# Value weights taken in blocks of 128 input channels, each split once, for own values, carried state and sample values

**Profile.** One profiled execution on the slowest core, in us unless ns is written; L12 is line 12 of the kernel. 1 busy time (PEld: TensorE's weight loads), 2 busy tenths in 40 slices (PEclk: granted clock), 3 DMA queues, 4 the chain that ended last, 5 costly groups with the idle time before them and its releaser, 6 DMA issues.

```text
span 395.0 us, 6426 instructions; the slowest of 8 cores (392.5 to 395.0 us)
## 1 busy us (share of the span) xinstructions
PE 373.3 (95%) x2641; PEld 352.5 (89%) x2641; DVE 241.6 (61%) x399; ACT 202.0 (51%) x267; POOL 86.8 (22%) x52
## 2 busy tenths in 40 slices
PE   0899999999999999999999999999988999999993
PEld 0688999999999999999999999988866688899993
DVE  5769685757766849495769495782664480154213
ACT  4695672289662398632696912888262332210031
POOL 0000214201722003612005500465623410000000
PEclk9999999999999999999999999999998999999997
DMA  7992245215335132353152092911287549599601
GB/s 181 330 318 81 108 137 196 65 45 174 106 86 194 55 61 115 106 144 136 56 172 104 7 273 78 289 69 38 61 224 190 187 129 320 158 316 327 251 2 56
DMA packets 21246, 58.70 MB, mean 149 GB/s; under 512 B 2432, under 2 KB 7424, under 8 KB 21216
## 3 DMA queue, kind: packets, MB, share of 16 engines
q1 hardware_dynamic: 21216, 58.28, 47.3%
HBM read 56.63 MB, written 1.64 MB: 148 GB/s over the span
## 4 chain that ended last, share of the span: by engine, by line
PE 71%; ACT 13%; issue 6%; DVE 4%; DMA 3%; POOL 1%; SPq 0%; POOLq 0%; DVEq 0%; ACTq 0%
PE ps L532 25%; PE ps L500 13%; PE ps L501 12%; PE ps L502 12%; PE ps L787 4%; DMA xraw<-in_x_prefix 3%; DVE ti L1394 2%; ACT L998 1%; PE ps L584 1%; POOL rowhl L474 1%; ACT whi L875 1%; ACT xcs L962 1%; ACT L972 1%; DVE ti L1386 1%; ACT tr L979 1%
## 5 line engine op out<-in xcount | busy, mean ns | idle before, releaser
L500 PE MATMUL ps<-xa,whi 128*128 128x344 f32 x288 | 93.2, 324 | 0.9 <-DVE wlo L1244 0.9
L502 PE MATMUL ps<-xa,wlo 128*128 128x344 f32 x288 | 91.9, 319 | 0.0
L501 PE MATMUL ps<-xa,whi 128*128 128x344 f32 x288 | 91.9, 319 | 0.0
L532 PE MATMUL ps<-xn,raw 128*128 128x136 f32 x640 | 77.3, 279 | 0.6 <-ACT pads L1042 0.6
L532 PEld LDWEIGHTS ps<-xn,raw 128*128 128x128 f32 x640 | 76.2, 190 | 1.0 <-ACT pads L1042 0.9
L500 PEld LDWEIGHTS ps<-xa,whi 128*128 128x128 f32 x288 | 54.2, 188 | 1.8 <-DVE wlo L1244 1.4
L501 PEld LDWEIGHTS ps<-xa,whi 128*128 128x128 f32 x288 | 54.1, 188 | 0.2 <-issue 0.2
L502 PEld LDWEIGHTS ps<-xa,wlo 128*128 128x128 f32 x288 | 54.1, 188 | 0.0
L450 POOL TENSOR_TENSOR wlo<-raw,whi 128x1024 fp32r<-128x1024 f32 x10 | 26.5, 2651 | 114.3 <-ACT whi L875 114.3
L1358 DVE SCALAR_TENSOR_TENSOR xc<-xbuf,vec,xc 128x1024 f32<-128x1024 f32 (+1 forms) x48 | 35.8, 815 | 0.0
L500 PE MATMUL ps<-xa,rowhl 128*128 128x512 f32 x56 | 24.0, 428 | 3.9 <-POOL rowhl L474 3.2
(11 more groups left out here) (241 smaller groups left out, 685.7 us busy)
## 6 DMA issues: line engine op xcount, KB each, us to landing
raw<-in_w_tiles SPq DMA_DIRECT2D x72, 512.0 KB, 7.4
lraw<-in_w_tiles SPq DMA_DIRECT2D x16, 512.0 KB, 7.6
xraw<-in_x_prefix SPq DMA_DIRECT2D x4, 896.0 KB, 14.1
rowraw<-in_x_rows SPq DMA_DIRECT2D x14, 256.0 KB, 4.4
graw<-in_w_gates SPq DMA_DIRECT2D x8, 128.0 KB, 3.4
xraw<-in_x_own SPq DMA_DIRECT2D x1, 544.0 KB, 6.1
xf<-in_x_own SPq DMA_DIRECT2D x1, 544.0 KB, 6.6
out_y<-xf SPq DMA_DIRECT2D x2, 272.0 KB, 2.7
```

Source lines behind the costliest of these rows:

```text
L500: pe.matmul(dst, wh, mh, start=first, stop=False)
L501: pe.matmul(dst, wh, ml, start=False, stop=False)
L502: return pe.matmul(dst, wl, mh, start=False, stop=last)
L532: ins = pe.matmul(ps[:, bank, c0:c0 + OWN], w[:, k, :], operand[:, k, :], start=k == 0, stop=k == KT - 1)
```

**Timings so far.**

| | before |
|---|---|
| median of 3 runs | 398.58 us (397.99 to 411.49) |
| the profiled execution's own time | 396.8 us |
| its span, slowest core (all cores) | 395.0 us (392.5 to 395.0) |
| PE busy | 373.3 us, 95% |
| DVE, ACT, POOL busy | 241.6, 202.0, 86.8 us |
| HBM read | 56.63 MB |
| PE busy in 245 to 345 us | 95.7 of 100 us |

**Task.**

```python
proj = jnp.einsum('btd,dn->btn', rms_norm(x, norm_g), w_in)
x_lru, z_lru, q, k, v, z_gla, a_lo, gate_logits = jnp.split(proj, IN_SPLITS, axis=-1)
...
def step(S, inp):                       # gated linear attention, one chunk
    qc, kc, vc, gc = inp
    b = jnp.cumsum(gc, axis=2)
    ...
    o = (jnp.einsum('bhts,bhsv->bhtv', att, vc)
         + jnp.einsum('bhtd,bhdv->bhtv', qc * jnp.exp(b), S))
    S_new = (jnp.exp(b_last[:, :, 0, :])[..., None] * S
             + jnp.einsum('bhsd,bhsv->bhdv', kc * jnp.exp(b_last - b), vc))
...
merged = g_a * y_a + g_b * y_b          # y_a: recurrent branch, y_b: attention branch
out = x + jnp.einsum('btd,de->bte', merged, w_out)
```

**Patch.**

- The value weights come as eight 512 KB blocks of 128 input x 1,024 output channels, once. ScalarE takes the high part of each; GpSimd (blocks 0 and 1) or VectorE (the rest) the low part.
- `unit(k)` serves three sums with block k: 128 own tokens as rows against all 1,024 value channels (6 matmuls of 512 columns, fp32r), the four heads' state (12 matmuls of 256 columns, fp32r), and the 8 sample tokens (4 float32 matmuls of 256 columns).
- `v_tile`, the transposes of values and `state` are gone. M is stored as high (ScalarE) and low (VectorE) part, and its second half has PSUM banks of its own.
- The items of M follow one another without value tiles between them. In the last head, `z7` moves behind `x7`, and ScalarE's, VectorE's and GpSimd's work is reordered; VectorE takes over the high parts of seven of the key tiles.
- `ya` 0 to 2 stand together behind the units.

```diff
--- before.py
+++ after.py
-    JOBS += [f"K{_h}", f"z{_a}", f"zg{_a}", f"x{_a}", f"ga{_a}", f"gb{_a}", f"z{_b}", f"x{_b}", f"zg{_b}", f"ga{_b}", f"gb{_b}"]
+    JOBS += [f"K{_h}", f"z{_a}", f"zg{_a}", f"x{_a}", f"ga{_a}", f"gb{_a}"]
+    JOBS += [f"z{_b}", f"x{_b}"] if _h < HEADS - 1 else [f"x{_b}", f"z{_b}"]
+    JOBS += [f"zg{_b}", f"ga{_b}", f"gb{_b}"]
...
+        def m_hi(c):
+            return xa[:, 8 + c, 512:1024]
+
+        def m_lo(c):
+            return xa[:, 4 + c, 512:1024] if c < KT // 2 else xa[:, c, 0:512]
+
+        vv = xf[:, 0:2, 512:1024]
...
         def m_bank(c):
-            return 4 + (c + 1) % 4
-
-        def m_stored(c):
-
-            return s["m_act" if c % 2 == 0 else "m_dve"], c // 2 + 1
+
+            return 4 + (c + 1) % 4 if c < KT // 2 else c - KT // 2
+
+        def unit_split(k):
+
+            return whi[:, k % HL].rearrange("p a b -> p (a b)"), wlo[:, k % HL].rearrange("p a b -> p (a b)")
+
+        def unit_raw(k):
+            return tile_at(N_V + k).rearrange("p a b -> p (a b)")
+
+        def y_bank(i):
+
+            return (6, 7, 0, 1)[i % 4]
 
...
-            for m in range(N_V, N_V + VT):
-                load(m)
             for j in range(2, len(M_ITEMS)):
...
                     sp.dma_start(masks[:, :], t["level_masks"]).then_inc(s["mask_in"], 16)
-                if j >= PT:
-                    load(N_V + VT + j - PT)
-            load(N_V + VT + PT)
+                if j >= 4:
+                    load(N_V + j - 4)
             sp.wait_ge(s["m_done"], 2)
             sp.dma_start(st0[:, :, :], t["state_gla"]).then_inc(s["st0_in"], 16)
-            for m in range(N_V + VT + PT + 1, N_YB):
+            for m in range(N_V + len(M_ITEMS) - 4, N_YB):
                 load(m)
...
-                else:
-                    keys_lo(0)
-                    rows_lo(0)
-                gates_lo(2 * h + 1)
+                    gates_lo(2 * h + 1)
+            keys_lo(0)
+            gates_lo(KT - 1)
+            rows_lo(0)
             keys_lo(1)
-            for j in range(1, len(M_ITEMS)):
+            rows_lo(1)
+            for j in range(2, PT):
+                keys_lo(j)
                 rows_lo(j)
-                if j < PT - 1:
-                    keys_lo(j + 1)
-
+
+            def values_lo(k):
+                pool.wait_ge(s["v_hi"], k + 1)
+                hi, lo = unit_split(k)
+                pool.tensor_tensor(lo, unit_raw(k), hi.bitcast(F32), ALU.subtract).then_inc(s["v_lo"], 1)
+
+            rows_lo(PT)
+            pool.wait_ge(s["xn_hi"], 1)
+            pool.wait_ge(s["job_done"], N_V)
+            pool.tensor_tensor(xnl[:, :, 0:CHUNK], xn[:, :, 0:CHUNK], xnh[:, :, :].bitcast(F32), ALU.subtract).then_inc(s["xn_lo"], 1)
+            rows_lo(PT + 1)
+            rows_lo(PT + 2)
+            values_lo(0)
+            rows_lo(PT + 3)
+            rows_lo(PT + 4)
+            values_lo(1)
+            rows_lo(PT + 5)
+            rows_lo(PT + 6)
...
-                if h > 0:
+                if 0 < h < HEADS - 1:
                     z_tile(i1)
                 all_tokens(f"x{i1}", 2 * i0)
                 if h == 0:
@@ -658,26 +672,23 @@
                 else:
                     pe.wait_ge(s["r_tanh"], i0)
                 gate(i0, 1, B)
-                if h == 0:
+                if h in (0, HEADS - 1):
                     z_tile(i1)
                 zg_tile(i1)
                 if h == HEADS - 1:
+                    pe.wait_ge(s["i_tanh"], i0 + 1)
+                    gate(i0, 0, B)
                     pe.wait_ge(s["x_out"], 2 * KT)
                     transpose_keys(h, A)
-                ga_tile(i1)
-                pe.wait_ge(s["i_tanh"], i0 + 1)
-                gate(i0, 0, B)
+                    ga_tile(i1)
+                else:
+                    ga_tile(i1)
+                    pe.wait_ge(s["i_tanh"], i0 + 1)
+                    gate(i0, 0, B)
                 gb_tile(i1)
...
-            def v_tile(j):
-                if j == 0:
-                    pe.wait_ge(s["r_tanh"], KT - 1)
-                elif j % 2 == 0:
-                    pe.wait_ge(s["v_ok"], j // 2)
-                own_product(N_V + j, 3, j % 2 * OWN, xn)
...
-            v_tile(0)
-            v_tile(1)
-            m_item(0)
             pe.wait_ge(s["kT_out"], HEADS)
             gate(KT - 1, 1, A)
-            v_tile(2)
-            v_tile(3)
-            m_item(1)
+            m_item(0)
             pe.wait_ge(s["i_tanh"], KT)
             gate(KT - 1, 0, A)
-            v_tile(4)
-            v_tile(5)
-            m_item(2)
-            m_item(3)
-            v_tile(6)
-            v_tile(7)
-            m_item(4)
-            m_item(5)
-            pe.wait_ge(s["r_tanh"], KT)
-            pe.wait_ge(s["v_ok"], 4)
-            turn(lambda j: vT[:, j, 0:CHUNK], CHUNK, VT, s["vtr_done"], 0)
-            m_item(6)
-            pe.wait_ge(s["vv_ok"], 1)
-            for d in range(2):
-                ins = pe.transpose(ps[:, 0, d * P:(d + 1) * P], vTs[:, d], ident[:, :])
-            ins.then_inc(s["vtr_done"], 1)
-            for j in range(PT, 2 * PT):
+            for j in range(1, 2 * PT):
                 m_item(j)
-                if j >= PT + 2:
-                    if (j - PT) % 2 == 0:
-                        level((j - PT) // 2 - 1)
+                if j == 2 * PT - 3:
+                    level(0)
+                if j == 2 * PT - 2:
+                    level(1)
+
+            def unit(k):
+
+                pe.wait_ge(s["v_lo"], k + 1)
+                if k == 0:
+                    pe.wait_ge(s["xn_lo"], 1)
+                    pe.wait_ge(s["m_lo"], 4)
+                vh, vl = unit_split(k)
+                for g in range(2):
+                    cols = slice(512 * g, 512 * (g + 1))
+                    product(ps[:, 4 + g, :], xnh[:, k, :], xnl[:, k, 0:CHUNK], vh[:, cols], vl[:, cols], k == 0, k == KT - 1)
+                pe.wait_ge(s["m_lo"], max(6, k + 1))
+                for h in range(HEADS):
+                    cols, keys = slice(DV * h, DV * (h + 1)), slice(DK * h, DK * (h + 1))
+                    product(ps[:, h // 2, h % 2 * DV:(h % 2 + 1) * DV], m_hi(k)[:, keys], m_lo(k)[:, keys], vh[:, cols], vl[:, cols],
+                            k == 0 and h % 2 == 0, k == KT - 1, skip=True)
+                if k == 0:
+                    pe.wait_ge(s["m_lo"], 7)
+                for h in range(HEADS):
+                    ins = pe.matmul(ps[QUAD * h:QUAD * h + SLEN, 2, 0:DV], xn[:, k, CHUNK:OWN], unit_raw(k)[:, DV * h:DV * (h + 1)],
+                                    start=k == 0, stop=k == KT - 1)
+                ins.then_inc(s["job_done"], 1)
 
...
                 else:
-                    pe.wait_ge(s["vv_ok"], 3)
+                    pe.wait_ge(s["lev_kept"], KEPT[LV - 1])
                     pe.wait_ge(s["hz_ok"], KT)
-                own_product(ya_tile(i), i % 2, 0, zs)
-
-            def state(h):
-                n = state_tile(2 * h)
-                slot = slot_of(n)
-                both = raw[:, slot:slot + 2] if slot < 8 else lraw[:, slot - 8:slot - 6]
-                pe.wait_ge(*landed(n))
-                pe.wait_ge(*landed(n + 1))
-                pe.wait_ge(*m_stored(KT - 2))
-                pe.wait_ge(*m_stored(KT - 1))
-                for k in range(KT):
-                    ins = pe.matmul(ps[:, m_bank(h), 0:DV], mf(k)[:, h * DK:(h + 1) * DK], both[:, :, k, :], start=k == 0, stop=k == KT - 1)
-                ins.then_inc(s["job_done"], 2)
-
-            ya(0)
-            ya(1)
-            level(LV - 1)
-            pe.wait_ge(s["r_tanh"], KT)
-            for h in range(3):
-                state(h)
-            pe.wait_ge(s["kt_ok"], 1)
-            pe.wait_ge(s["lev_kept"], KEPT[LV - 1])
-            turn(lambda h: ktb[:, h, 0:CHUNK], CHUNK, HEADS, s["ktr_done"], 3)
-            state(3)
+                own_product(N_YA + i, 6 + i % 2, 0, zs)
+
+            for k in range(KT):
+                unit(k)
+                if k == 0:
+                    level(2)
+                if k == 2:
+                    level(3)
+                if k == 5:
+                    pe.wait_ge(s["kt_ok"], 1)
+                    pe.wait_ge(s["m_lo"], KT)
+                    for h in range(HEADS):
+                        ins = pe.transpose(ps[:, 3, h * P:(h + 1) * P], ktb[:, h, 0:CHUNK], ident[:, :])
+                    ins.then_inc(s["ktr_done"], 1)
             pe.wait_ge(s["ktT_ok"], 1)
             pe.transpose(ps[:, 3, 0:P], ktbs, ident[:, :]).then_inc(s["ktr_done"], 1)
-            ya(2)
+            for i in range(3):
+                ya(i)
 
...
-                act.activation(dst, src, ACT.Copy).then_inc(s["vv_ok"], 1)
+                act.activation(m_hi(c), ps[:, m_bank(c), :], ACT.Copy, scale=vec[:, c, R_NG:R_NG + 1]).then_inc(s["m_hi"], 1)
+
+            def values_hi(k):
+                act.wait_ge(*landed(N_V + k))
```

(219 more changed lines are left out.)

61 lines of the change are left out of this document (23 added, 38 removed).

**After the run.** Change in run time: +4.7%.

The changed kernel takes 416.6 us (median of 4 runs, 415.38 to 417.04) against 398.28 us: 1.0471 times the time before, 95% interval 1.0447 to 1.0495. It is slower by 18.3 us by these two medians, and by 18.8 us by the ratio, which leaves out one run of the kernel before of 411.49 us. The difference by spans is 19.2 us.

A forecast was written before the change was run, and what follows sets the result against it. TensorE, busy 95.7 of the 100 us in which the change acts, was taken as the bound: 30.0 us removed, 26.8 added, 3.2 gained, eaten by about 3 us of new waits; 398.3 us expected, range 393.5 to 404.

The forecast's parts named there:

- no change: Whole kernel: a time within 2% of the kernel before, given a chance of 0.87.
- lost filler: First items of M: value tiles between them had hidden their preparation; without them, new waits of about 3 us.
- 2 to 6 us of waiting: TensorE's waiting over 16 items of M; the kernel before was said to pay about 3 us of it already.
- new waits of about 3 us eat the 3.2 us gained: TensorE up to the attention output: added waiting cancels the 3.2 us of its work saved.
- The forecast's other side: Items of M: row loads queue behind weight blocks, 3.6 us an item, near 407 us; slower by over 2%, chance 0.08.
- The removed work: TensorE loses value tiles (14.8 us), value transposes (1.1 us) and state products (14.1 us), together 30.0 us.
- the stretch behind the attention output: End of the kernel: the 50 us there keep their work.
- The units: Value work added to TensorE: eight units at 3.35 us each, 26.8 us.
- TensorE's own work: Where the change acts: 30.0 us removed and 26.8 us added, so TensorE gains 3.2 us.
- The number of items: M: 16 items, each 2.8 us of TensorE work.
- The second read of the value weights: Weight loads: the second read goes, but TensorE waited for no weight here.

**Why the prediction was wrong.**

The kernel was forecast at 398.3 us (393.5 to 404) with 0.87 on no change; it takes 416.6.

**The main cause** is that value work was moved from where it cost almost nothing to where it is paid in full. M is summed in 14 items, seven for each half. Before, 15.9 us of value tiles and transposes stood between its first items, while VectorE, ScalarE and GpSimd worked through the last gates, the recurrences, the attention levels and the row splits. In the order in which their queues stand, these hold up M whether TensorE has work or not. The change takes this filler out and does the value work in units behind M, 28.3 us where 14.0 us of state products had been. The second half's second item came only 3.4 us earlier (293.9 against 297.3 us), and the stretch from there to the attention output grew from 42.5 to 65.9 us. The run that shows it: the kernel before, with nothing changed but that its value work stands behind M, was 18.5 us slower (394.2 to 412.7 us by median span), about as slow as the changed kernel (413.4), with none of its units and splits. Some 4.4 us of its loss are waits between its value tiles that the changed kernel does not have, and its waits in front stand at other items, so that the two come out so close is partly chance; about 14 us of it are the place. The change also reorders tiles of the last head and other work of three engines, which no run took apart.

**The step that failed** is the one on lost filler: "2 to 6 us of waiting", "new waits of about 3 us eat the 3.2 us gained". It priced the items one by one (splits 3.1 us, loads 3.2 us, against 2.8 us of matmuls) and let the second half of M follow on the first. For the first eight items that pricing held: TensorE waited 3.3 us for rows there. In all, though, it waited 19.7 us for rows where it had waited 3.2, 16.5 us more instead of 3. The prediction never asked what other engine's chain ends before the second half. The timelines before had it: the second half's second row stood on ScalarE behind an exponential whose inputs VectorE had ready at 288.3 us, while TensorE came for the row at 295.1 us. In the changed kernel VectorE was ready at 286.8 us, only 1.5 us earlier, and TensorE came at 282.7, 12.4 us earlier. It then waited 11.2 us instead of 2.1, and the item began 3.4 us earlier.

**The forecast's other side** came closest in size (407 us) but by another mechanism, row loads queued behind weight blocks. Row loads took 4.5 us against 4.4 before, and in the 10 us that hold most of the longest wait DMA was busy 6%.

**The order of the queues** was not in the prediction. The changed kernel waited 11.2 us before the second half's second item, because its row, long loaded, stood behind an exponential on ScalarE and behind the new split of own tokens on GpSimd; it waited 5.1 us in a circle (level product on TensorE, distances on VectorE, exponential on ScalarE, then the next row). With the rows put ahead at both places it took 403.9 instead of 413.4 us, with the splits moved from GpSimd to VectorE as well 401.9. With the rows put ahead at the first place alone the second half's second item began at 281.1 us, so nothing but the order of the queues had held it to 293.9; yet only 3.0 us came through, as TensorE waited again two items later. This is no second cause to be added: it says how much of the lost filler another arrangement of the same work wins back, 11.5 of 19.2 us. The 7.7 us left were not taken apart; in the last of these kernels TensorE still waited 8.2 us for rows and 3.1 us for M's low parts.

**What was right.** The removed work was 30.0 us as counted, and the stretch behind the attention output kept its length, 55.2 us before and 55.4 us after (the forecast said 50). The units were mis-sized a little: 3.55 us for most instead of 3.35, 28.3 us instead of 26.8, since the first matmul after the four sample products stands 0.43 us and not 0.23 from the next. Behind a transpose, in one unit, it stands 0.23 us and the unit takes 3.30 us. TensorE's own work thus fell by 1.7 us, not 3.2. The number of items was wrong (14, not 16), which by itself made the expected waiting longer, not shorter. The second read of the value weights did go (HBM read 52.44 against 56.63 MB), and brought nothing, as TensorE had waited for no weight.

**The clock.** After the 11.2 us of idleness twelve matmuls stood 0.43 us apart instead of 0.23, and again after the 5.1 us: 24 x 0.2 = 4.8 us, where the kernel before lost 1.8. From 285 to 295 us, nearly all of it idle, the granted clock is 0.52, about the lower of its two levels, 1.2 GHz. The Trainium skill, page "TensorE: Matmul & The Clock Gate", section "Wait — 56ns, not 53.3ns?", has 426.7 ns from start to start for 512 columns at 1.2 GHz; the trace agrees with 0.43 us. At 2.4 GHz it has 215.7 ns, where this trace shows 0.23 us; for this kernel the trace's number counts.

**What to carry to other kernels.**

Work that fills a queue while other engines catch up is free; before it is moved or removed, find the next point where this engine meets another one's chain, and read in the kernel before when that chain's inputs from the other engines are ready, not only how long the engine waits. What is taken from in front brings the start forward only as far as those inputs allow, the rest comes back as waiting, and whatever is put behind is paid in full. Here 15.9 us taken from in front brought the start 3.4 us forward. In an in-order queue, put what feeds the busy engine ahead of what waits for a third engine.

**What the runs showed that was not expected.**

- VectorE's products of the levels were several times longer while GpSimd split rows. In the changed kernel's VectorE timeline the first level's three ran while GpSimd was idle but for the last 0.3 us, the second level's three, with as many columns, while it was busy without a break (289.6 to 299.2 us):

```profile
288.84 1.09 DVE L1521 TENSOR_TENSOR lev<-lev,qown 128x384 f32<-128x384 f32 x3
...
292.61 5.41 DVE L1521 TENSOR_TENSOR lev<-lev,qown 128x384 f32<-128x384 f32 x3
```

  In the kernel before it is the other way round, and so is GpSimd (busy from 295.6 to 298.6 us, then idle until 302.3):

```profile
295.51 3.27 DVE L1504 TENSOR_TENSOR lev<-lev,qown 128x384 f32<-128x384 f32 x3
...
299.30 1.08 DVE L1504 TENSOR_TENSOR lev<-lev,qown 128x384 f32<-128x384 f32 x3
```

  The Trainium skill, page "SBUF — State Buffer", section "SBUF: two separate sides", says that a VectorE operation with two SBUF inputs and a GpSimd operation that reads SBUF exclude each other on a shared pair of ports for a whole instruction; 1.09 against 5.41 us agrees. With the splits of values and own tokens moved off GpSimd the second level's three took 2.18 us. No run changed this alone.
- Two changes of order that each took away a wait were worth 3.0 and 4.2 us alone and 9.5 us together: a wait that is taken away alone partly comes back at the next point.
- The four sample products of a unit, 8 rows each in a quarter of the array, take 0.55 us together; a single float32 product of 128 rows and that width takes 0.43 us.
